# Modulation bias: from a matmul in each chunk to spare partitions of the row buffer

## The chip, the cores and the metric

The kernel runs on one core of a Trainium2 chip. The metric is the device time of one execution in microseconds; the median over runs is compared. TensorE is called PE below, VectorE DVE, ScalarE ACT, GpSimd POOL, and SyncE, which here only issues loads and stores, SP.

## The reference

One layer of a diffusion backbone: 512 latent tokens and 256 context tokens of width 1024, float32. What matters here is the head of the layer, the modulation:

```python
mod_x = (silu(c)     @ w_mod + b_mod)   # 1024 -> 6144: shift, scale, gate, twice
mod_c = (silu(c_ctx) @ w_mod + b_mod)
sh1, sc1, g1, sh2, sc2, g2 = split(mod_x, 6)
hx = rms_norm(x, attn_pre)   * (1 + sc1)  + sh1
hc = rms_norm(ctx, attn_pre) * (1 + csc1) + csh1
```

Then come one q/k/v projection (1024 to 1536), attention in two groups of heads (one windowed, one global, both also over the context), an output projection, and a mixture of 32 experts with 2 of them for each token. `g1`, `sh2`, `sc2` and `g2` are used behind the attention.

## The kernel before, in words

The engines' programs are written out by hand, each in a fixed order, with semaphores between them. The 6144 columns of `w_mod` are worked in 12 chunks (`NMOD`) of 512 columns (`CHUNK`). For chunk `i` these steps follow one another:

- SP loads 2 MB of `w_mod` into one of four buffers `mslot`.
- `mod_chunk(i)` on PE: the stationary operand `spad` holds silu(c) and silu(c_ctx) in two columns of 32, for each of eight slices of 128 rows. Four groups of 32 output partitions take two slices each, so bank 6 of PSUM then holds four partial sums, in partitions 0, 32, 64 and 96 for the latent tokens and in 1, 33, 65 and 97 for the context. A last matmul adds the bias to the first group: stationary is column `i` of the identity over 12 partitions, moving is `bmod`, the bias as 12 rows of 512. It signals `mod_done`.
- `mod_row(i)` on ACT copies bank 6 into the row buffer `modrow` in SBUF (`modrow_ready`).
- `mod_spread(i)` on PE adds the four partial sums and lays the result out: with `modrow` as stationary and a selector of 0 and 1 of two columns (`sel2`) the result becomes columns; for the gates (chunks 4, 5, 10, 11) `selb`, a selector of 128 equal columns, is stationary and the sum goes to all partitions. It signals `modx_done`.
- `mod_take(i)` on DVE puts it away (`modx_taken`).

What PE does around it, in order: chunks 0 and 1 with their spreads; transposes of the first half of the normed tokens (`x_transposes`); chunk 2; the second half; spread 2; chunk 3, spread 3; then the projection in six turns (`project(t)`, order of token tiles 0, 1, context, 2, 3, context). Chunks 4, 5 lie within turn 1 and 8, 9 within turn 4; 6 and 10 behind turns 1 and 4; 7 and 11 behind turns 2 and 5, ahead of the `head_transposes` of the turn before. The transposes wait for DVE's and ACT's work on the heads. Attention, output projection, routing and 16 pairs of experts follow.

ACT first issues twelve loads from its own queue, among them the constants `cst` and the bias, and then makes `spad`. POOL clears `spad` before (`spad_zero`). PE waits for the bias load (`bmod_in`) once, ahead of chunk 0. ACT's squares of the input, POOL's inverse root and the scaling by DVE and ACT (`xn_ready`) come between chunk 0 and the transposes. In the profile, line 436 is the chunk's matmuls, 438 the bias matmul, 857 the copy into `modrow`, 452 and 449 the two kinds of spread, 468 the transposes of the input, 516 the projection, 494 the transposes of the heads, 745 and 801 the matmuls of the experts. Each float32 matmul stands in the trace as two instructions.

Of the kernel before, what the change touches and what calls it, by code (L numbers as in the profile page):

```python
# [20 lines left out]
F32 = mybir.dt.float32  # L21
# [4 lines left out]
ACT = mybir.ActivationFunctionType  # L26
AX = mybir.AxisListType

P = 128
D = 1024  # L30
SEQ, CTX = 512, 256
NT, NC = SEQ // P, CTX // P
# [4 lines left out]
HD = 64  # L37
# [8 lines left out]
CHUNK = 512  # L46
NMOD = 6 * D // CHUNK
CAP = 64
PAIRS = NE // 2
ROUNDS = SEQ // CAP  # L50
SCALE = HD ** -0.5
GRID_W = 64
THETA = 10000.0


CST = {}
_at = 0
for _name, _width in (("ident", P), ("cos", NT * HD), ("sin", NT * HD), ("selb", P), ("sel2", 2),
                      ("iota", CAP), ("rev", EPG), ("half", 8), ("prev", P), ("next", P), ("before", P)):
    CST[_name] = (_at, _at + _width)  # L60
    _at += _width
# [4 lines left out]
def shape_constants():  # L66
    t = np.zeros((P, CST_WIDTH), np.float32)
    i, j = np.arange(P)[:, None], np.arange(P)[None, :]

    def put(name, v):  # L70
        t[:, CST[name][0]:CST[name][1]] = v

    put("ident", (i == j).astype(np.float32))
    axis = HD // 2
    inv = (THETA ** (-np.arange(0, axis, 2, dtype=np.float32) / axis)).astype(np.float32)
    tok = np.arange(SEQ)
    ang = np.concatenate([(tok // GRID_W).astype(np.float32)[:, None] * inv,
                          (tok % GRID_W).astype(np.float32)[:, None] * inv], axis=1)
    cos = np.repeat(np.cos(ang), 2, axis=1).reshape(NT, P, HD)
    sin = np.repeat(np.sin(ang), 2, axis=1).reshape(NT, P, HD)  # L80
    sin[:, :, 0::2] *= -1
    put("cos", cos.transpose(1, 0, 2).reshape(P, -1))
    put("sin", sin.transpose(1, 0, 2).reshape(P, -1))
    put("selb", np.repeat((np.arange(P) % 32 == 0)[:, None], P, axis=1))
    put("sel2", np.stack([np.arange(P) % 32 == 0, np.arange(P) % 32 == 1], axis=1))
    put("iota", np.arange(CAP)[None, :])
    put("rev", EPG - np.arange(EPG)[None, :])
    put("half", -0.5)
    put("prev", np.where(j >= i, 0.0, NEG))
    put("next", np.where(j <= i, 0.0, NEG))  # L90
    put("before", (i < j).astype(np.float32))
    return t


def backbone_layer(nc, x, c, ctx_tok, c_ctx, w_mod, b_mod, attn_pre, attn_post, w_in, a_sink, bq_norm, bk_norm,
                   a_out, b_out, w_out, ffn_pre, ffn_post, w_group, b_group, w_router, b_router,
                   w_gate, w_up, w_down, cst_dram, out):
    KB = 1024
# [4 lines left out]
    def at(name, shape, dt, off):  # L103
        return nc.alloc_sbuf_tensor_at(name, shape, dt, offset=BASE + off)
# [11 lines left out]
    mslot = [at(f"mslot{j}", [P, KD, CHUNK], F32, 16 * KB * j) for j in range(4)]  # L116
# [6 lines left out]
    rope_tmp = [at(f"rope_tmp{g}", [P, 10, HD], F32, (76 + 4 * g) * KB) for g in range(2)]  # L123
    KS = at("KS", [P, KVH, 2, 2 * HD], F32R, 84 * KB)
    gains = at("gains", [P, 10, HD], F32, 88 * KB)
    bmod = at("bmod", [NMOD, CHUNK], F32, 88 * KB + 2560)
    modrow = at("modrow", [P, CHUNK], F32, 88 * KB + 2560 + 2048)
    spad = at("spad", [P, KD, 32], F32, 88 * KB + 2560 + 4096)
    ctx_tmp = at("ctx_tmp", [P, 2, HD], F32, 88 * KB + 2560 + 4096 + 1024)
# [69 lines left out]
    cst = keep("cst", [P, CST_KEPT], F32)  # L199
# [28 lines left out]
    def k_(name):  # L228
        return cst[:, CST[name][0]:CST[name][1]]
# [4 lines left out]
    with ctx:  # L234
        PS = ctx.enter_context(nc.psum_tensor("PS", [P, 8, CHUNK], F32))

        def sem(name):
            return ctx.enter_context(nc.semaphore(name))
# [30 lines left out]
            "scat_done", "acc_added", "mwt_done", "mt_ready", "hid_ready", "hidT_done", "hidT_ready",  # L269
            "yH_ready", "y_split", "shifted", "end_sq", "end_rstd", "end_scaled"))  # L270
        end_ready = [sem("end_first_ready"), sem("end_second_ready")]
        final_added, y_half, bmod_in, sum_ready, ta_ready, ctx_in, xtx_out, xtc_out = map(sem, (
            "final_added", "y_half", "bmod_in", "sum_ready", "ta_ready", "ctx_in", "xtx_out", "xtc_out"))
        last_split, last_scat, row_done, row_taken, wr_ready, mixg_ready, x1_ready, wslot_ready = map(sem, (
# [61 lines left out]
        def mod_slot(i):  # L336

            return i if i < 4 else i % 2
# [83 lines left out]
        def _(pe):  # L422
# [6 lines left out]
            def mod_chunk(i):  # L429

                pe.wait_ge(wmod_in[mod_slot(i)], 16 if i < 4 else 16 * ((i - 4) // 2 + 2))
                if i:
                    pe.wait_ge(modrow_ready, i)
                for kk in range(2):
                    for g in range(4):
                        mm(PS[32 * g:32 * g + 32, 6, :], spad[:, 2 * g + kk, :], mslot[mod_slot(i)][:, 2 * g + kk, :],  # L436
                           start=(kk == 0), stop=(kk == 1 and g > 0))
                mm(PS[0:32, 6, :], ident[0:NMOD, i:i + 1].to_broadcast([NMOD, 32]), bmod[:, :],  # L438
                   start=False, stop=True).then_inc(mod_done, 1)

            def mod_spread(i):

                pe.wait_ge(modrow_ready, i + 1)
                if i:
                    pe.wait_ge(modx_taken, i)
                else:
                    pe.wait_ge(ncol_ready, 1)
                if i // 2 in (2, 5):
                    last = mm(PS[:, 7, :], k_("selb"), modrow[:, :], start=True, stop=True)
                else:  # L450
                    for b in range(4):
                        last = mm(PS[:, 7, 2 * b:2 * b + 2], modrow[:, b * P:(b + 1) * P], k_("sel2"),
                                  start=True, stop=True)
                last.then_inc(modx_done, 1)

# [375 lines left out]
        def _(act):  # L831
# [4 lines left out]
            def spread(v, shape):  # L836
                return v.rearrange("(a n) -> a n", a=1).to_broadcast(shape)

            act.dma_start(bmod[:, :], b_mod[0].rearrange("(i n) -> i n", n=CHUNK)).then_inc(bmod_in, 16)
            act.dma_start(wr[:, :, 0:NG], w_group[0].rearrange("(k p) n -> p k n", p=P)).then_inc(small_in, 16)  # L840
            act.dma_start(wr[:, :, NG:], w_router[0].rearrange("(k p) n -> p k n", p=P)).then_inc(small_in, 16)
            act.dma_start(rbias[:, 0:NG], spread(b_group[0], [P, NG])).then_inc(small_in, 16)
# [10 lines left out]
            def mod_row(i):  # L853
                act.wait_ge(mod_done, i + 1)
                if i:
                    act.wait_ge(modx_done, i)
                fn(modrow[:, :], PS[:, 6, :], ACT.Copy).then_inc(modrow_ready, 1)

            mod_row(0)

# [623 lines left out]
        @block.gpsimd  # L1484
        def _(pool):
            G = nc.gpsimd
            own = [0]
            G.memset(spad[:, :, :], 0.0).then_inc(spad_zero, 1)
            pool.wait_ge(cst_in, 32)

            def inverse_root(n, sums, means, roots, a, b, done):

                G.tensor_scalar(means[:, a:b], sums[:, a:b], 1.0 / n, EPS, ALU.mult, ALU.add).then_inc(pool_own, 1)  # L1493
                own[0] += 1
                pool.wait_ge(pool_own, own[0])
                G.tensor_tensor(roots[:, a:b], means[:, a:b], k_("half")[:, 0:1].to_broadcast([P, b - a]),
                                ALU.pow).then_inc(done, 1)

            pool.wait_ge(in_sq, NT + NC)
            inverse_root(D, ss, ms, rstd, S_IN, S_IN + 6, in_rstd)  # L1500
            for t, ti in enumerate(TURN):
                pool.wait_ge(bsq_ready, t + 1)
                inverse_root(HD, bss, bms, brs, 0 if ti < NT else 8, 10, brstd_ready)

            pool.wait_ge(row_done, 1)
            G.tensor_tensor(wr[:, :, :], wr[:, :, :], modcol[:, 3, 0, :].rearrange("p (k o) -> p k o", o=1).to_broadcast(
                [P, KD, NG + NE]), ALU.mult).then_inc(wr_ready, 1)
            for g in range(2):
                pool.wait_ge(grp_sq, 4 * (g + 1))
                inverse_root(512, ss, ms, rstd, S_GRP + 4 * g, S_GRP + 4 * g + 4, grp_rstd)  # L1510
            for ti in range(NT):
                pool.wait_ge(mix_sq, ti + 1)
                inverse_root(D, ss, ms, rstd, S_MIX + ti, S_MIX + ti + 1, mix_rstd)
                pool.wait_ge(ffn_sq, ti + 1)
                inverse_root(D, ss, ms, rstd, S_FFN + ti, S_FFN + ti + 1, ffn_rstd)
            pool.wait_ge(proj_done[1], NT)
            for ti in range(NT):
                G.memset(acc[:, ti, :], 0.0).then_inc(zeroed, 1)

            G.memset(hid[:, :], 0.0).then_inc(hid_ready, 1)  # L1520
            G.memset(MT[:, :].bitcast(F32), 0.0).then_inc(mt_ready, 1)
            pool.wait_ge(mid_cut, NT)
            G.tensor_tensor(xparts[:, 2, NT - 1, :], rest_tmp[:, :], xparts[:, 1, NT - 1, :],
                            ALU.subtract).then_inc(parts_ready, 1)
            pool.wait_ge(h2t_done, NT)
            G.memset(yH[:, :].bitcast(F32), 0.0).then_inc(zeroed, 1)
            G.memset(yL[:, :].bitcast(F32), 0.0).then_inc(y_split, 1)
            for tiles in ((0, 1), (2, 3)):
                for ti in tiles:
                    pool.wait_ge(end_sq, ti + 1)  # L1530
                    inverse_root(D, ss, ms, rstd, S_END + ti, S_END + ti + 1, end_rstd)
                ti = tiles[0] // 2
                pool.wait_ge(end_scaled, ti + 1)
                G.tensor_tensor(acc[:, ti, :], acc[:, ti, :], x1[:, ti, :], ALU.add).then_inc(end_ready[0], 1)
# [23 lines left out]
```

## Time and profile before

| | us |
|---|---|
| median of 3 runs | 969.12 (968.78 to 970.60) |
| the profiled execution, its own time | 966.69 |
| its span in the trace | 964.5 |
| PE busy | 890.4 |
| DVE busy | 411.3 |
| ACT busy | 256.4 |
| POOL busy | 44.6 |

The span is from the first to the last instruction in the trace; 2.2 us lie around it. Busy times are of one profiled execution. The granted clock of PE over the span was 0.977 of full speed. All starts in the rows below are counted from the start of the span.

### The profile page before, as it was taken

What the parts mean: (1) busy time and instruction counts of PE and PEld (TensorE: products, weight loads), DVE (VectorE), ACT (ScalarE), POOL (GpSimd) and SP (SyncE); (2) the same over time, 40 slices, a digit from 0 to 9 for tenths busy, and PEclk for the clock granted to TensorE, in tenths of its full rate; (3) what the DMA queues carried; (4) which work ended last, traced back from release to release, by engine and by line L of the source; (5) the groups of instructions that cost most, each with busy time, mean ns of one, the idle gap of its engine ahead of it and who ended that gap; (6) DMA issues with size and microseconds to landing.
All of it is one profiled execution on the core that took longest, in us unless ns stands there. A gap on an engine that the chain in (4) does not pass through costs nothing.

```text
span 964.5 us, 13866 instructions
## 1 busy us (share of the span) xinstructions
PE 890.4 (92%) x5299; PEld 470.0 (49%) x5299; DVE 411.3 (43%) x748; ACT 256.4 (27%) x532; POOL 44.6 (5%) x59
## 2 busy tenths in 40 slices
PE   3799999979999999949999999999999999999982
PEld 1443644645566644535555455544555355544531
DVE  0414614666687714363344243332344243333335
ACT  2421311366656533421110111011111111011101
POOL 0001101100000001140000000000000000000004
PEclk9999999999999999968999999999999999999996
DMA  9973414310000072075999999999999999999942
GB/s 325 389 283 128 174 48 158 151 41 1 2 1 1 1 263 85 1 259 194 358 392 393 397 397 391 392 397 397 392 391 397 397 393 390 397 397 393 390 193 87
DMA packets 109096, 246.73 MB, mean 256 GB/s; under 512 B 8404, under 2 KB 8572, under 8 KB 109064
## 3 DMA queue, kind: packets, MB, share of 16 engines
q1 hardware_dynamic: 105664, 244.36, 67.6%
q10 hardware_dynamic: 3400, 1.94, 0.7%
q8 instruction: 20, 0.33, 0.1%
q14 instruction: 12, 0.10, 0.0%
HBM read 244.18 MB, written 2.10 MB: 255 GB/s over the span
## 4 chain that ended last, share of the span: by engine, by line
PE 88%; DVE 3%; DMA 3%; ACT 3%; issue 2%; POOL 1%; SPq 0%; POOLq 0%; ACTq 0%; DVEq 0%
PE PS L745 23%; PE PS L801 12%; PE PS L516 10%; PE PS L721 9%; PE PS L657 6%; PE PS L609 4%; PE PS L733 4%; PE PS L734 3%; PE PS L593 3%; DMA mslot<-in_w_mod 3%; PE PS L436 2%; PE PS L574 2%; ACT Pb L972 2%; PE PS L595 1%; PE PS L438 1%
## 5 line engine op out<-in xcount | busy, mean ns | idle before, releaser
L745 PE MATMUL PS<-slot,xT 128*64 128x512 f32 x1024 | 226.2, 594 | 0.0
L745 PEld LDWEIGHTS PS<-slot,xT 128*64 128x64 f32 x1024 | 71.9, 137 | 142.1 <-issue 142.0
L1413 DVE TENSOR_TENSOR acc<-PS,acc 128x512 f32<-128x512 f32 x128 | 79.4, 683 | 99.6 <-PE PS L734 99.6
L801 PE MATMUL PS<-slot,hidT 128*64 128x512 f32 x512 | 113.4, 595 | 0.8 <-DVE hidT L1423 0.8
L516 PE MATMUL PS<-win,hT 128*128 128x512 f32 (+1 forms) x256 | 100.7, 542 | 0.0
L721 PE MATMUL PS<-M,xparts 128*128 128x128 bf16 x1536 | 93.3, 222 | 1.5 <-DVE M L1387 1.5
L1042 ACT ACTIVATE xT<-PS,modcol 128x128 f32<-128x128 f32 x64 | 24.1, 456 | 260.8 <-PE PS L721 260.8
L721 PEld LDWEIGHTS PS<-M,xparts 128*128 128x128 bf16 x1536 | 89.4, 99 | 5.8 <-issue 5.6
L516 PEld LDWEIGHTS PS<-win,hT 128*128 128x128 f32 x256 | 47.0, 190 | 43.4 <-issue 41.9
L801 PEld LDWEIGHTS PS<-slot,hidT 128*64 128x64 f32 x512 | 35.3, 137 | 66.5 <-issue 64.0
L1428 DVE TENSOR_TENSOR yL<-PS,yH 128x512 fp32r<-128x512 f32 x32 | 22.1, 692 | 102.2 <-ACT yH L1055 100.5
L972 ACT ACTIVATE Pb<-PS,nm 128x768 f32<-128x768 f32 (+2 forms) x64 | 52.4, 818 | 19.2 <-DVE nm L1260 18.6
L733 PE MATMUL PS<-yH,MT 128*128 128x512 f32 x136 | 57.4, 422 | 0.0
L657 PE MATMUL PS<-wout,oT 128*128 128x512 f32 x128 | 56.5, 594 | 0.8 <-ACT oT L950 0.8
L1253 DVE TENSOR_REDUCE mx<-PS 128x1 f32<-128x768 f32 (+2 forms) x64 | 54.5, 852 | 1.1 <-PE PS L578 1.0
L1230 DVE COPY PT<-PS 128x512 f32<-128x512 f32 (+2 forms) x64 | 37.8, 591 | 39.3 <-PE PS L595 39.2
L734 PE MATMUL PS<-yL,MT 128*128 128x512 f32 x136 | 53.5, 393 | 0.0
L1409 DVE TENSOR_REDUCE wslot<-PS 128x1 f32<-128x512 f32 x16 | 11.1, 692 | 90.1 <-PE PS L778 90.1
L609 PE MATMUL PS<-PT,V 128*64 128x512 f32 (+2 forms) x192 | 45.6, 562 | 0.3 <-DVE PT L1230 0.3
L1055 ACT ACTIVATE yH<-PS 128x512 fp32r<-128x512 f32 x32 | 19.1, 598 | 93.7 <-PE PS L801 93.7
L1493 POOL TENSOR_SCALAR ms<-ss 128x1 f32<-128x1 f32 (+2 forms) x15 | 8.0, 533 | 759.1 <-ACT end_junk L1076 518.4
L436 PE MATMUL PS<-mslot,spad 128*32 128x512 f32 x192 | 26.5, 675 | 15.4 <-ACT spad L852 8.3
(202 smaller groups left out, 938.6 us busy)
## 6 DMA issues: line engine op xcount, KB each, us to landing
slot<-in_w_gate SPq DMA_DIRECT2D x128, 512.0 KB, 11.4
slot<-in_w_up SPq DMA_DIRECT2D x128, 512.0 KB, 11.5
slot<-in_w_down SPq DMA_DIRECT2D x64, 1024.0 KB, 12.2
mslot<-in_w_mod SPq DMA_DIRECT2D x12, 2048.0 KB, 9.1
win<-in_w_in SPq DMA_DIRECT2D x3, 2048.0 KB, 20.3
wout<-in_w_out SPq DMA_DIRECT2D x1, 4096.0 KB, 14.1
xin<-in_x SPq DMA_DIRECT2D x1, 2048.0 KB, 14.7
x<-in_x SPq DMA_DIRECT2D x1, 2048.0 KB, 7.9
```

What stands on the lines that cost most here:

```text
L436: mm(PS[32 * g:32 * g + 32, 6, :], spad[:, 2 * g + kk, :], mslot[mod_slot(i)][:, 2 * g + kk, :], start=(kk == 0), stop=(kk == 1 and g > 0))
L516: last = mm(o, hT[:, k, ti * P:(ti + 1) * P], win[:, k, lo:hi], start=(k == 0), stop=(k == KD - 1))
L609: last = mm(PS[64 * hh:64 * hh + 64, 6, q0:q1], V[:, kb, kv * HD:(kv + 1) * HD], PT[pr % 2][:, hh, kb, q0:q1], start=(n == 0), stop=(n == 5))
L657: last = mm(PS[:, 4 + 2 * g + n, :], oT[g][:, k, ti * P:(ti + 1) * P], wout[:, 4 * g + k, n * 512:(n + 1) * 512], start=(k == 0), stop=(k ...
L721: last = mm(PS[:, k // 4, (k % 4) * P:(k % 4 + 1) * P], xparts[:, part, ti, k * P:(k + 1) * P], M[:, ti, :, :].rearrange("p e c -> p (e c) ...
L733: mm(o, lhs, yH[:, half], start=start, stop=False)
L734: mm(o, lhs, yL[:, half], start=False, stop=True).then_inc(done, 1)
L745: last = mm(PS[CAP * e:CAP * (e + 1), 3 + m, :], xT[:, k, CAP * e:CAP * (e + 1)], slot[j][:, e, k % 4, :], start=(k == 0), stop=(k == KD - 1))
L801: last = mm(PS[CAP * e:CAP * (e + 1), 6 + n, :], hidT[:, f, CAP * e:CAP * (e + 1)], down_slot(4 + f // 2)[:, e, f % 2, n * 512:(n + 1) * 512],
L972: fn(Pb[:, u % 4, off:end], S[:, off:end], ACT.Exp, bias=nm[:, u % 8:u % 8 + 1], scale=SCALE, accum_out=rs[:, u:u + 1]).then_inc(p_ready, 1)
L1253: then(V_.tensor_reduce(out=mx[:, u % 2:u % 2 + 1], in_=S[:, off:end], axis=AX.X, op=ALU.max))
L1413: tt(a, PS[:, (5, 6, 7, 0, 1, 5, 6, 7)[s], :], a, ALU.add).then_inc(acc_added, 1)
```

## The change

The bias matmul is gone from `mod_chunk`. The 12 rows of the bias are loaded once into partitions 100 to 111 of `modrow` itself, which the chunk's result does not use. ACT copies only partitions 0 to 97 into `modrow`, so the bias rows stay there for all chunks. The selector of the spread becomes one for each chunk: besides the four partial sums it takes in partition 100 + `i`. For the gates the selector is one column, read 128 times, in place of 128 stored columns. Partitions 96 to 127 of `modrow` are cleared by POOL at the start, ahead of its clearing of `spad`; ACT waits for that (`row_zero`) ahead of the bias load. The tile `cst` shrinks from 850 to 744 columns.

```diff
+BIAS_ROW = 100
-for _name, _width in (("ident", P), ("cos", NT * HD), ("sin", NT * HD), ("selb", P), ("sel2", 2),
+for _name, _width in (("ident", P), ("cos", NT * HD), ("sin", NT * HD), ("sel", 2 * 12),
...
-    put("selb", np.repeat((np.arange(P) % 32 == 0)[:, None], P, axis=1))
-    put("sel2", np.stack([np.arange(P) % 32 == 0, np.arange(P) % 32 == 1], axis=1))
+    sel = np.zeros((P, NMOD, 2), np.float32)
+    for who in range(2):
+        sel[np.arange(who, P, 32), :, who] = 1
+        sel[BIAS_ROW + np.arange(NMOD), np.arange(NMOD), who] = 1
+    put("sel", sel.reshape(P, -1))
...
@@ mod_chunk(i)
                 for kk in range(2):
                     for g in range(4):
-                        mm(PS[32 * g:32 * g + 32, 6, :], spad[:, 2 * g + kk, :], mslot[mod_slot(i)][:, 2 * g + kk, :],
-                           start=(kk == 0), stop=(kk == 1 and g > 0))
-                mm(PS[0:32, 6, :], ident[0:NMOD, i:i + 1].to_broadcast([NMOD, 32]), bmod[:, :],
-                   start=False, stop=True).then_inc(mod_done, 1)
+                        last = mm(PS[32 * g:32 * g + 32, 6, :], spad[:, 2 * g + kk, :],
+                                  mslot[mod_slot(i)][:, 2 * g + kk, :], start=(kk == 0), stop=(kk == 1))
+                last.then_inc(mod_done, 1)
+
+            def sel(i, n):
+                a = CST["sel"][0] + 2 * i
+                return cst[:, a:a + n]
...
@@ mod_spread(i)
-                    last = mm(PS[:, 7, :], k_("selb"), modrow[:, :], start=True, stop=True)
+                    last = mm(PS[:, 7, :], sel(i, 1).to_broadcast([P, P]), modrow[:, :], start=True, stop=True)
                 else:
                     for b in range(4):
-                        last = mm(PS[:, 7, 2 * b:2 * b + 2], modrow[:, b * P:(b + 1) * P], k_("sel2"),
+                        last = mm(PS[:, 7, 2 * b:2 * b + 2], modrow[:, b * P:(b + 1) * P], sel(i, 2),
                                   start=True, stop=True)
...
@@ ACT
-            act.dma_start(bmod[:, :], b_mod[0].rearrange("(i n) -> i n", n=CHUNK)).then_inc(bmod_in, 16)
+            act.wait_ge(row_zero, 1)
+            act.dma_start(modrow[BIAS_ROW:BIAS_ROW + NMOD, :], b_mod[0].rearrange("(i n) -> i n", n=CHUNK)).then_inc(bmod_in, 16)
...
-                fn(modrow[:, :], PS[:, 6, :], ACT.Copy).then_inc(modrow_ready, 1)
+                fn(modrow[0:98, :], PS[0:98, 6, :], ACT.Copy).then_inc(modrow_ready, 1)
...
@@ POOL
+            G.memset(modrow[96:128, :], 0.0).then_inc(row_zero, 1)
+            pool.wait_ge(row_zero, 1)
             G.memset(spad[:, :, :], 0.0).then_inc(spad_zero, 1)
```

## Rows read from the trace of the kernel before

**Rows 1.** The page: busy time of the engines; the chain that ended last, by engine.
```profile
PE 890.4 (92%) x5299; PEld 470.0 (49%) x5299; DVE 411.3 (43%) x748; ACT 256.4 (27%) x532; POOL 44.6 (5%) x59
...
PE 88%; DVE 3%; DMA 3%; ACT 3%; issue 2%; POOL 1%; SPq 0%; POOLq 0%; ACTq 0%; DVEq 0%
```

**Rows 2.** The chain, 26 to 60 us: start, us, what.
```profile
5.12 24.34 DMA mslot<-in_w_mod
...
29.50 3.64 PE PS L436 x16
33.14 0.98 PE PS L438 x2
...
34.15 0.61 ACT modrow L857
...
34.80 1.05 PE PS L452 x8
35.85 4.34 PE PS L468 x24
...
43.02 2.77 PE PS L468 x24
...
51.15 9.12 PE PS L516 x21
```

**Rows 3.** Timeline of PE: start, us, operation, [idle before, releaser].
```profile
14.31 3.64 PE L436 MATMUL PS<-mslot,spad 128*32 128x512 f32 x16 [8.26 <-ACT spad L852]
17.88 1.91 PE L438 MATMUL PS<-bmod,cst 12*32 12x512 f32 x2
...
78.65 1.92 PE L436 MATMUL PS<-mslot,spad 128*32 128x512 f32 x16
80.50 1.04 PE L438 MATMUL PS<-bmod,cst 12*32 12x512 f32 x2
81.47 7.13 PE L516 MATMUL PS<-win,hT 128*128 128x512 f32 x16
```

**Rows 4.** Groups of instructions, 0 to 300 us: the bias matmuls, busy and mean.
```profile
L438 PE MATMUL PS<-bmod,cst 12*32 12x512 f32 x24 | 13.3, 637 | 0.0
```

**Rows 5.** Timelines of ACT, DVE and POOL, first 52 us.
```profile
1.63 0.66 ACTq L839 DMA_DIRECT2D bmod<-in_b_mod  x1
...
12.71 1.28 ACT L852 ACT_TABLE_LOAD   x1 [12.71 <-issue]
...
29.21 2.74 DVE L1127 TENSOR_SCALAR xin<-xin,rstd 128x1024 f32<-128x1024 f32 x4 [6.53 <-POOL rstd L1496]
...
0.72 0.31 POOL L1488 MEMSET spad<- 128x256 f32 x1 [0.29 <-POOLq L1548]
```

**Rows 6.** SP's three loads of `win`: the timeline's row, and times to landing.
```profile
25.80 15.66 SPq L363 DMA_DIRECT2D win<-in_w_in  x3
...
DMA to landing us min/median/max: 20.1/20.3/20.3
```

**Rows 7.** Timeline of all engines around chunk 7, 100 to 125 us.
```profile
113.74 0.42 DVE L1201 TENSOR_TENSOR KS<-pn,KS 128x256 fp32r<-128x256 f32 x1
...
116.31 1.53 PE L494 MATMUL PS<-cst,QS 128*128 128x128 f32 x12
116.42 0.60 ACT L857 ACTIVATE modrow<-PS 128x512 f32<-128x512 f32 x1 [3.32 <-PE PS L438]
```

**Rows 8.** Source views, weight loads: stationary read 128 times (L534), stored columns (L449).
```profile
L534 PEld LDWEIGHTS PS<-wr,modcol x16: 190/190/192, 191.0 to 193.0; 128*128 128x128 f32 x16
...
L449 PEld LDWEIGHTS PS<-modrow,cst x8: 190/190/192, 88.0 to 190.6; 128*128 128x128 f32 x8
```

**Rows 9.** Windows: length, busy of PE, PEld, DVE, ACT, POOL, granted clock, DMA share, GB/s.
```profile
37.00:38.00 1.00, 1.00 (x6) 1.00 (x6) 0.42 (x2) 0.13 (x1) 0.00 (x0) 0.50 1.06 391
...
39.00:40.00 1.00, 1.00 (x7) 0.95 (x5) 0.69 (x1) 0.38 (x1) 0.00 (x0) 0.57 1.06 389
```

**Rows 10.** Windows, the experts: the same columns.
```profile
600.00:800.00 200.00, 200.00 (x1358) 99.66 (x1356) 71.56 (x126) 28.32 (x50) 0.00 (x0) 1.00 1.04 395
```

More of the change, by code:

```diff
@@ L125, in backbone_layer @@
     gains = at("gains", [P, 10, HD], F32, 88 * KB)
-    bmod = at("bmod", [NMOD, CHUNK], F32, 88 * KB + 2560)
     modrow = at("modrow", [P, CHUNK], F32, 88 * KB + 2560 + 2048)
@@ L271, in backbone_layer @@
         end_ready = [sem("end_first_ready"), sem("end_second_ready")]
+        row_zero = sem("row_zero")
         final_added, y_half, bmod_in, sum_ready, ta_ready, ctx_in, xtx_out, xtc_out = map(sem, (
```

## The prediction

> **What bounds the kernel now.** I read the page first. PE is busy for 92% of the span and holds 88% of the chain that ended last [rows 1], so work taken off PE counts wherever PE is not waiting. The change acts between 14 and 195 us only, so the question is where PE waits there, and whether anything later hangs on a clock of its own. The chain from 26 to 60 us shows the first place: a load of `w_mod` (buffer 1) from 5.12 us holds PE until 29.50 [rows 2]. From there the chain is PE, piece after piece, with only ACT's 0.61 us copy of the row and then PE again between. The bias matmul of chunk 1 stands in that chain with 0.98 us, and the timeline shows the same at a chunk inside the projection: bias from 80.50, next matmul from 81.47 [rows 3]. Chunk 0 is different: it runs from 14.31 to 19.79, and PE then has nothing to do but its spread before the load frees it at 29.50.
>
> Behind the projection I looked for what doesn't move with PE. In the experts PE is busy for all of 200 us in 200 us while the DMA engines are as full, at 395 GB/s [rows 10]. Both are near their limit, so an earlier start matters only if it is an earlier start for both. It is: SP starts the experts' loads on signals of PE's attention and output projection (`av_done`, `proj_done`) and of DVE's `x1_ready`, which follows it, and every later load on `slot_used`. Nothing there waits for a fixed time. So what is won by 195 us should reach the end.
>
> **Part 1, the removed matmul.** Twelve of them are 24 instructions [rows 4]. Their mean of 637 ns is no price: neighbours overlap. I take the distance of starts: 81.47 - 80.50 = 0.97 us [rows 3]; the chain's 0.98 of chunk 1 agrees [rows 2]. Bounds: the rows show a pair of projection matmuls of the same width at 7.13/8 = 0.89 us, and the bias pair's own duration of 1.04. The bias pair also changes the shape of the stationary tile twice (to 12x32 and back); without it one change remains, and I take that as being inside the 0.97.
> - Chunk 0: 1.91 us at the slow start [rows 3], worth nothing. What hides it is the load that holds PE until 29.50. It makes ACT's squares of the input, and so the scaled tokens, earlier by that much, which is cover for later.
> - Chunk 1: 0.98. Its copy, spread and the transposes follow at once. The transposes would begin at 35.85 - 0.98 = 34.87, and need the scaled tokens, which DVE finished at 29.21 + 2.74 = 31.95 [rows 5]. They are ready.
> - Chunks 2 and 3: 0.97 each. The projection then would begin at 51.15 - 2.9 = 48.2 and needs the first third of `win`: issued at 25.80, landed 20.3 later, at 46.1 [rows 6]. That leaves 2.1 us. The second and third are issued in the 15.66 us of the same row, some 5.2 apart, while the projection takes 7 us or more for a third; they are further off.
> - Chunks 4, 5, 8, 9 inside the projection: PE goes from the bias straight to the next projection matmul [rows 3], and its spread is done later. 0.97 each.
> - Chunks 6, 7 and 10, 11: here PE goes on to the head transposes, which need DVE's last operation on the heads. For chunk 7 that ended at 113.74 + 0.42 = 114.16, the transposes began at 116.31 [rows 7]. DVE's work began from a projection result that lies ahead of chunk 6, so two bias matmuls, 1.94 us, go out of PE's side and none out of DVE's: the transposes want to begin at 114.37. 0.2 us of the 2.15 is left. So the gain fits, but this is the step closest to failing; a further 0.2 to 0.3 lost at each of the two places of this kind (the second is behind chunk 10 and 11, 70 us later) is the bound. ACT's copies of the next turn stand behind its copy of chunk 7's row at 116.42 [rows 7], which PE's bias released, so they move too.
>
> Sum: 11 x 0.97 = 10.7 us. With the bounds, 11 x 0.89 = 9.8, and 11 x 1.04 = 11.4.
>
> **Part 2, the spread.** Same count, same widths; the bias comes in with the 128 partitions that are read anyway. For the four gate chunks the stationary is now one column read 128 times. The kernel has such a stationary in line 534, and its weight load takes 190 ns, as do the stored columns of line 449 [rows 8]. Cost 0. Cover isn't needed.
>
> **Part 3, ACT's copy** of 98 partitions in place of 128: the free width of 512 stays, and I see no row in which partitions change ACT's time. Taken as 0; a gain would be at most small against its 0.60 [rows 7].
>
> **Part 4, the start.** POOL clears 32 x 512 ahead of `spad`. The clearing of 128 x 256 took 0.31 us [rows 5]; for twice the width I estimate up to 0.62, at least 0.31. It begins at 0.72, so `row_zero` is there between 1.0 and 1.4 us; ACT comes to the bias load at 1.63 [rows 5]. The new wait is therefore met already. `spad` is cleared by 1.8 at the latest and used behind ACT's table load, which begins at 12.71. If the wait did hold ACT, then nine more loads, the table load, `spad` and chunk 0 stand behind it. What covers that: chunk 0 may slip until its row copy, the squares and scaling reach the transposes late, 34.87 against 31.95, that is 2.9 us, and 1.9 more because chunk 0 is shorter by its bias. So 0, between 0 and 0 for any delay under 4.8 us.
>
> **Part 5, fewer constants.** 106 columns x 4 B x 128 partitions = 54 KB less is loaded ahead of the load that frees PE at 29.50. At 391 GB/s [rows 9] that is 0.14 us earlier at most. I take 0 and keep 0.14 as a bound.
>
> **The clock.** PE was granted half of full speed (1.2 GHz of 2.4) in the window 37 to 38 us, and still 0.57 on average in 39 to 40 [rows 9], during transposes only; before the fall it had waited until 29.50, then worked with a gap for the row copy. The same 24 transposes take 4.34 us there and 2.77 in the second half [rows 2]: the fall costs 1.6 us. The bias matmul ran shortly before it, at 33.14. Without it PE is less busy ahead of the fall, so I expect the fall again and don't count on its loss. One such fall more or less is +-1.6 us.
> The Trainium skill (TensorE: Matmul & The Clock Gate, Part 4: PE-mode transpose) says that transposes do not count as activity for the clock as matmuls do. This trace speaks half for it: the clock fell while transposes ran, but it was also back at full speed before chunk 2's matmuls.
>
> **Sum and base.** Against the profiled execution: span 964.5 - 10.7 = 953.8, time 966.69 - 10.7 = 956.0. The runs' median is 2.4 us above that execution, so the median becomes 969.12 - 10.7 = 958.4.
>
> **The rivals.**
> (a) The clock stays down longer. With the bias gone, only chunk 2's matmuls stand between the two halves of transposes; the half level of 37 to 40 us may last over them. Price: chunk 2 at the half level takes 3.64 in place of 1.85 (from 80.50 - 78.65) [rows 2, 3], 1.8 more, and the second transposes 4.34 in place of 2.77, 1.6 more. The gain is 10.7 - 3.4 = 7.3: 961.8. For: the chip fell there once. Against: it came back during transposes alone.
> This is what the rule of that page of the Trainium skill would give, were it to hold in full.
> (b) Part of the gain is eaten by DVE's heads or by `win`: the cover of 0.2 us goes at both places and each loses up to 1 us (one bias matmul), 8.7 left: 960.4. For: the two slacks of 0.2. Against: they are positive.
> (c) The gain doesn't reach the end, because the DMA engines, not PE, set the pace of the experts. For: both are full [rows 10]. Then the experts' time grows by what the loads lack, up to all of the 10.7: 969. Against: PE has no idle time there, and the loads' starts move with PE.
> (d) Slower: the bias load lands late. PE waits for `bmod_in` ahead of chunk 0, and the load now stands behind `row_zero` in ACT's queue. Before, it held nothing at 14.31 although issued at 1.63, so it takes under 12.7 us. It costs from a chunk 0 that starts 4.8 us late, at 19.1, and takes up the whole gain when it starts at 19.1 + 10.7 = 29.8, a landing 28 us after its issue. The load of `w_mod` took 24.34 us under the same traffic [rows 2], but with 2 MB, not 24 KB.
>
> **How the numbers follow.** The full gain, with one fall of the clock more or less: 0.80. (a) 0.08, (b) 0.05, (c) 0.03, (d) and anything like it 0.04. Two runs of this kernel differ by up to 1.8 us, so 0.2% is about what can be told from no change. Faster by more than that: 0.80 + 0.08 + 0.05 = 0.93; same 0.03; slower 0.04. The range: below, 958.4 less 0.7 (1.04 for each bias), 0.14 and the 1.6 of a fall that doesn't come is 956.0, and I take 955.8; above, it reaches to rival (a) with 0.8 for the lower price of a bias, 962.6. That leaves out the rare ends of the first case, and (c) and (d).
>
> **What would show it.** In the trace after: no L438; starts of L436 and the next matmul 1.85 us apart inside the projection; chunk 1 still at 29.4 to 29.5, released by the load; the transposes from 34.9; the projection from 48.2; everything behind the projection 10.7 earlier; no wait of PE ahead of the head transposes of 3 or more tenths of a us; the experts with PE full, and the same length. The prediction is wrong if PE waits for `win` near 48 us, if PE waits for DVE's heads, if the granted clock has more half-speed stretches, or if the experts take longer by what was won.

## The result, and the profile after

| | us |
|---|---|
| median of 4 runs | 952.39 (950.26 to 953.90) |
| the kernel before, 4 runs | 968.95 (966.19 to 970.60) |
| ratio | 0.9838, 95% interval 0.982 to 0.9856 |
| the profiled execution, its own time | 953.90 |
| its span | 951.9 |

The kernel became faster by 16.6 us (13.9 to 17.4 by the interval). The forecast was 10.7 us and 955.8 to 962.6, so the direction was right and the size was not. The two profiled executions differ by 12.6 us of span.

The page of the kernel after, busy times and the chain by engine; PE is 13.0 us less busy than in [rows 1], which is the 24 instructions gone (13.3 us in [rows 4]):
```profile
PE 877.4 (92%) x5275; PEld 468.4 (49%) x5275; DVE 411.3 (43%) x748; ACT 256.5 (27%) x532; POOL 45.2 (5%) x60
...
PE 88%; DVE 3%; ACT 3%; DMA 3%; issue 2%; POOL 1%; SPq 0%; POOLq 0%; DVEq 0%; ACTq 0%
```

Its chain from 26 to 60 us, against [rows 2]. Line 440 is now the chunk, 460 the spread, 476 the transposes, 524 the projection:
```profile
4.96 24.36 DMA mslot<-in_w_mod
...
29.36 3.68 PE PS L440 x16
...
33.06 0.61 ACT modrow L866
...
33.71 1.87 PE PS L460 x8
35.58 5.22 PE PS L476 x24
40.80 2.07 PE PS L440 x16
42.87 2.77 PE PS L476 x24
...
50.05 9.98 PE PS L524 x23
```
The bias matmul is gone from behind chunk 1, but the spread takes 1.87 in place of 1.05 and the first transposes 5.22 in place of 4.34. Of the 2.9 us forecast for the head only 1.1 is there at the projection (51.15 to 50.05). The granted clock says why. The windows of the same stretch, columns as in [rows 9]:
```profile
34.00:35.00 1.00, 1.00 (x6) 1.00 (x7) 0.00 (x0) 0.00 (x0) 0.00 (x0) 0.50 1.06 389
...
37.00:38.00 1.00, 1.00 (x6) 1.00 (x5) 0.69 (x1) 0.39 (x1) 0.00 (x0) 0.50 1.06 389
...
41.00:42.00 1.00, 1.00 (x12) 0.24 (x8) 0.53 (x1) 0.23 (x1) 0.00 (x0) 0.89 1.05 385
```
In both executions chunk 1 itself ran at the half level (1.2 GHz). In this one the half level lasted on until 41 us; in that of before PE was back at full speed for the spread and had the half level again only from 36.4 to 39.9 us.

Behind the head the sum holds. The timeline of PE at chunk 4 shows the distance that [rows 3] let expect, 79.41 - 77.56 = 1.85 us from the chunk straight to the projection:
```profile
77.56 1.92 PE L440 MATMUL PS<-mslot,spad 128*32 128x512 f32 x16
79.41 7.13 PE L524 MATMUL PS<-win,hT 128*128 128x512 f32 x16
```
The step closest to failing held too. In the timeline around chunk 7, as in [rows 7], DVE ends at 111.14 and PE begins at 111.34:
```profile
110.72 0.42 DVE L1210 TENSOR_TENSOR KS<-pn,KS 128x256 fp32r<-128x256 f32 x1
...
111.34 1.53 PE L502 MATMUL PS<-cst,QS 128*128 128x128 f32 x12
```
POOL's new clearing is the estimated price, and off the path (groups of instructions, 0 to 30 us):
```profile
L1497 POOL MEMSET modrow<- 32x512 f32 x1 | 0.5, 520 | 0.3 <-POOLq L1559 0.3
```

The surprise lies at the other end of the kernel. Before, the timeline of PE behind the last expert matmuls reads as follows. Line 824 is two matmuls, four instructions in the trace, that take up `acc` ahead of the last scatters, line 733:
```profile
938.09 0.70 PE L824 MATMUL PS<-acc,cst 128*128 128x512 f32 x1
...
941.23 2.72 PE L824 MATMUL PS<-acc,cst 128*128 128x512 f32 x3 [2.44 <-issue]
...
942.96 1.42 PE L733 MATMUL PS<-yH,MT 128*128 128x512 f32 x1
```
And after:
```profile
929.24 1.98 PE L832 MATMUL PS<-acc,cst 128*128 128x512 f32 x4
931.71 0.50 PE L741 MATMUL PS<-yH,MT 128*128 128x512 f32 x1 [0.48 <-DVE bss L1466]
```
A wait of 2.44 us to which the profile gives no releaser ("issue") is gone, and so is a stretch at the half clock behind it, in which three instructions took 2.72 us. The wait stands between the two instructions of one matmul, where the program waits for no semaphore. From the first score matmul to the experts' last product nothing changed by more than 0.1 us. The change doesn't touch this place.

### The profile page after: what moved, and what is told of

Its sections match the earlier page's. It is cut to its first block, busy times and chain, and to the rows that moved or that the text cites. A ratio compares the mean times of both kernels' runs of the same rounds, so it can differ in the third digit from the quotient of the medians.

```text
span 951.9 us, 13819 instructions
## 1 busy us (share of the span) xinstructions
PE 877.4 (92%) x5275; PEld 468.4 (49%) x5275; DVE 411.3 (43%) x748; ACT 256.5 (27%) x532; POOL 45.2 (5%) x60
## 4 chain that ended last, share of the span: by engine, by line
PE 88%; DVE 3%; ACT 3%; DMA 3%; issue 2%; POOL 1%; SPq 0%; POOLq 0%; DVEq 0%; ACTq 0%
PE PS L753 23%; PE PS L809 12%; PE PS L524 10%; PE PS L729 9%; PE PS L665 6%; PE PS L617 4%; PE PS L741 4%; PE PS L742 3%; PE PS L601 3%; DMA mslot<-in_w_mod 3%; PE PS L440 2%; PE PS L582 2%; ACT Pb L981 2%; PE PS L603 1%; PE PS L583 1%
## 6 DMA issues: line engine op xcount, KB each, us to landing
wout<-in_w_out SPq DMA_DIRECT2D x1, 4096.0 KB, 12.6
```

## The experiments

Each kernel ran some executions beside the kernel before on the same chip. Medians of the same kernel differ between batches by up to 1.7 us (before: 968.58, 966.92, 968.39), so small differences are read from profiles.

**after_again**, the changed kernel unaltered. 

> The changed kernel unaltered, for more executions of both kernels. Theory F (the 3.4 us won between the last expert matmul and the last scatter matmuls hangs on the length of PE's program and is always there): 952 to 953, 16 below before, and in the trace no wait of some 2.4 us of PE at the four matmuls that stand between the experts and the last scatters. Theory C (all that is above 10.7 us is the clock of each execution, which varies): the difference to before falls towards 10.7 with more executions, and the end's wait comes and goes.

Measured: 952.30 (5 runs), before 968.58 (17 runs), ratio 0.9828 (0.9816 to 0.9841). The difference stays at 16.3, and the wait at the end is again absent. This speaks for theory F.

**drop_only**, the matmul and nothing else:
```diff
-                           start=(kk == 0), stop=(kk == 1 and g > 0))
-                mm(PS[0:32, 6, :], ident[0:NMOD, i:i + 1].to_broadcast([NMOD, 32]), bmod[:, :],
-                   start=False, stop=True).then_inc(mod_done, 1)
+                           start=(kk == 0), stop=(kk == 1))
+                last.then_inc(mod_done, 1)
```


> The kernel before without the 12 bias matmuls and nothing else changed: the constants, bmod, its load, ACT's copy and POOL stay as they were. Its output lacks the bias. If removing the matmuls is the whole of the change: same as the changed kernel, 952 to 953. If the smaller constants, the start or the copy had a part in it: slower than the changed kernel by that part. Theory F: no wait at the end. Theory C: a random one.

Measured: 951.39 (5 runs), ratio 0.9828 (0.9815 to 0.9841), as for the changed kernel. The runs of both overlap (950.03 to 953.27 and 949.96 to 953.32). So the smaller constants, POOL's clearing, ACT's narrower copy and the selector cost and give nothing that can be measured. Its profile shows the head as it is when the clock is up by the end of chunk 1; the chain:
```profile
29.55 3.68 PE PS L436 x16
...
34.97 2.68 PE PS L467 x24
...
46.68 13.41 PE PS L515 x31
```
The same 24 transposes take 2.68 us here, 4.34 in [rows 2] and 5.22 in the first profile after.

**matmul_back**, the changed kernel with a matmul of the old shape in each chunk:
```diff
+                mm(PS[0:32, 6, :], ident[0:NMOD, 20:21].to_broadcast([NMOD, 32]), cst[0:NMOD, 0:CHUNK],
+                   start=False, stop=True)
```


> The changed kernel with a matmul of the same shape put back at the end of each chunk, with a stationary of zeros, so the result is the same. Everything else of the change stays. If the matmuls are the whole: same as before, 967 to 969, under theory F with the wait at the end of the kernel back, as PE's program has its old length. Theory C: between 963 and 969, the wait not tied to it.

Measured: 968.51 (12 runs), ratio 1.0003 (0.9989 to 1.0018): the whole gain is undone by the matmuls alone. The wait at the end is back, 2.45 us. In the chain of the head one bias matmul costs 1.85, not 0.97, and the transposes behind it 4.94:
```profile
29.66 3.64 PE PS L440 x16
33.30 1.85 PE PS L444 x2
...
37.69 4.94 PE PS L480 x24
...
53.58 6.54 PE PS L528 x15
```

**pad12** puts the old length of PE's program back without the work:
```diff
             tr(PS[:, 7, 0:40], stage[:, :], ident[0:40, 0:40]).then_inc(cols_done, 1)
+            for j in range(12):
+                mm(PS[0:32, 0, 0:32], ident[0:NMOD, j:j + 1].to_broadcast([NMOD, 32]), ident[0:NMOD, 0:32],
+                   start=True, stop=True)
```


> The changed kernel with 12 small matmuls (12x32 stationary, 32 columns, into a bank that is unused then) at PE's start, in its idle time between 5 and 13 us. PE's program has the length of the kernel before again, at no time on the path. Theory F: the wait at the end is back, 3.4 us slower than the changed kernel, 956. Theory C: no difference to the changed kernel beyond 1 us, and no such wait.

Measured: 955.79 (4 runs, 952.03 to 957.24), ratio 0.9856 (0.9837 to 0.9875), 3.5 us above the changed kernel. Its timeline at the end:
```profile
929.38 0.70 PE L835 MATMUL PS<-acc,cst 128*128 128x512 f32 x1 [0.33 <-issue]
932.31 2.72 PE L835 MATMUL PS<-acc,cst 128*128 128x512 f32 x3 [2.23 <-issue]
```
Twelve small matmuls in the first 13 us of the kernel, where PE is otherwise idle, bring back a wait 900 us later. This part of the gain hangs on PE's program, as theory F says, and theory C (the clock of each execution) falls as its explanation.

**before_pad12**, the same 12 lines in the kernel before. 

> The kernel before with 12 small matmuls more at PE's start, off the path. If the wait at the end hangs on where in PE's program the last instructions lie, a further shift changes it: it goes (965) or grows. If any longer program has it alike: 968.5, with the same 2.4 us wait.

Measured: 964.24 (9 runs), ratio 0.9974 (0.9961 to 0.9987). A longer program is faster, by 2.7 us in the medians and 3.6 in the span (960.9 against 964.5), as the wait has gone:
```profile
938.36 1.98 PE L827 MATMUL PS<-acc,cst 128*128 128x512 f32 x4 [0.39 <-issue]
940.37 0.50 PE L736 MATMUL PS<-yH,MT 128*128 128x512 f32 x1
```
So it is not the length but where the last instructions come to lie. The DMA view has a kind of transfer "instruction". For one microsecond in which PE waits before (938 to 939), and for the one in which PE begins with line 832 in the changed kernel (929 to 930), it shows one each:
```profile
q8 instruction: 1, 0.02, 7.4%
```
```profile
q8 instruction: 1, 0.02, 5.8%
```
As shares of 16 engines for one microsecond these are transfers of 1.18 and 0.93 us. The load comes in both kernels, 0.6 to 0.7 us after the first instruction of line 824 or 832. Only in the one has PE to wait for what lies behind it. In the program this place is not the end of the experts' loop, for the last pair of experts is written out behind the loop. Between that pair and line 824 stands a branch (`pe.If`) over the further rounds, which this input skips: the product of line 745 has the 1024 instructions of 16 pairs and no more.

That PE waits for this load is not named by the view, but the seven profiles with the wait bear it out. Where the load took 0.92 us (pad12, back_late_pad, back_early_pad) the wait was 2.16 to 2.24; where it took 1.15 and 1.18 (matmul_back, before) it was 2.45 and 2.44; where it took 1.32 (before_b, before_c) it was 2.69 and 2.79. In all seven PE went on 1.3 to 1.5 us after the load had ended. That the branch is what starts the load is my reading of the program; no run here took the branch away.

**back_late_pad** and **back_early_pad** put the zero matmul of matmul_back into chunks 4 to 11 or 0 to 3 alone (`if i >= 4`, `if i < 4`), with 4 or 8 small matmuls at the start for the length. 

> The changed kernel with the zero matmul put back in the eight chunks 4 to 11 only, and 4 small matmuls in PE's idle time at the start, so that PE's program has the length of the kernel before and the wait at the end is there. To be set against the changed kernel padded to that length (955.8). If the late chunks cost what their rows show, 8 x 0.97 = 7.8: 963.6. If the 2 us that remain of the difference (12 matmuls cost 12.7 by medians, 10.7 by rows) come from the chunks at the head, no more than that; if they come from the late chunks, 965.6.

> The same with the zero matmul in chunks 0 to 3 only and 8 small matmuls at the start. By rows 3 x 0.97 = 2.9: 958.7. If the remaining 2 us are the half-speed clock at the head, where a bias matmul costs up to 1.85 and moves what follows: 960.7, and the trace shows bias matmuls of 1.85 us, or a head (first matmul of chunk 1 to first projection matmul) longer than 20.5 + 2.9 us.

Measured: 964.42 (12 runs, ratio 0.9968, 0.9956 to 0.9981) and 961.34 (5 runs, ratio 0.9941, 0.9928 to 0.9955). Against pad12 that is 8.6 for the late chunks (7.8 by rows) and 5.5 for the early ones (2.9 by rows). But pad12 had four runs and stood in another batch: by each kernel's distance to the kernel before of its own batch it would be 10.3 and 7.2. The medians price neither group to better than some 2 us. The profiles are closer. From the projection to the first score matmul (timeline, 47.02 to 191.04 in back_late_pad, 49.66 to 185.97 in pad12) the late chunks cost 7.7. In the head (chunk 1 to projection) back_early_pad needs 23.4, against 17.1 to 20.7 without the matmuls, which is 2.7 to 6.3 more by what the clock does. Its chain has the bias matmul of 1.85 us that the expectation asks for:
```profile
33.42 1.85 PE PS L447 x2
```

**warm8** fills PE's idle time ahead of chunk 1:
```diff
                 mod_spread(i)
+                for j in range(8 if i == 0 else 0):
+                    mm(PS[:, 0, 0:512], ident, cst[:, 0:512], start=True, stop=True)
```


> The changed kernel with 8 full matmuls of 128x512 whose result nobody reads, in PE's idle time between the spread of chunk 0 and the load that frees chunk 1. If the head is slow because PE comes to it at the half clock, chunk 1 takes 1.85 in place of 3.64 and the transposes 2.7 in place of 5.2, the head shrinks from 20.5 us to 15 to 17, and the time is 4 us below the changed kernel, 948, unless the wait at the end comes with the 8 matmuls more in PE's program, then 951. If the granted clock does not follow PE's activity there, the head stays at 20.5.

Measured: 952.94 (4 runs), ratio 0.9855 (0.984 to 0.987): not the 948 that was expected, and no faster than the changed kernel in other batches (952.30 to 952.39, ratios 0.9825 to 0.9838). The clock did follow, as the timeline shows: chunk 1 takes 1.92 and not 3.64, and the projection begins at 46.71.
```profile
20.50 8.56 PE L483 MATMUL PS<-cst 128*128 128x512 f32 x16
30.31 1.92 PE L440 MATMUL PS<-mslot,spad 128*32 128x512 f32 x16 [1.25 <-DMA mslot<-in_w_mod]
...
33.86 2.82 PE L476 MATMUL PS<-cst,xin 128*128 128x128 f32 x24
...
46.71 29.40 PE L526 MATMUL PS<-win,hT 128*128 128x512 f32 x64 [0.99 <-DVE hT L1148]
```
The head from chunk 1 to the projection shrank by 4.0 us against after_again, and that was given back: the load that frees chunk 1 landed 1.1 us later (30.3 against 29.2), the clock fell again behind the waits around spread 3 (1.7 us, below), and attention took 1.2 us more, for which I have no reason. Within the head PE also waited 1.0 us for DVE's last step on the tokens. The window, columns as before:
```profile
48.00:50.00 2.00, 2.00 (x4) 0.96 (x3) 0.74 (x3) 2.00 (x5) 0.00 (x0) 0.50 1.05 388
```
The first part of the projection took 29.40 for what takes 27.71 in after_again.

**warm_fill** is warm8 with two more:
```diff
             mod_chunk(3)
-            mod_spread(3)
             pe.wait_ge(xtx_out, KD)
             pe.wait_ge(xtc_out, KD)
+            mm(PS[:, 0, 0:384], ident, cst[:, 0:384], start=True, stop=True)
+            mod_spread(3)
+            mm(PS[:, 0, :], ident, cst[:, 0:512], start=True, stop=True)
```


> The kernel warm8 with two more unread matmuls where PE waits around spread 3. In warm8 PE came to the projection after 16.4 us, but at half speed from about 47.3 to 50.7 us, and the first 64 instructions of it took 29.40 in place of 27.71. If that fall comes from the two waits there, it goes: 1.7 us less than warm8, 951.2. If not: 953, and the fall is still there or lies elsewhere. The load of the first third of win, which landed at 46.6 in warm8, bounds what more there is.

Measured: 950.71 (5 runs), ratio to before 0.9812 (0.9788 to 0.9835); the changed kernel in the same batch 952.35. The fall is gone and the head has a new bound, the load of the first third of `win`, in the timeline:
```profile
44.72 1.10 PE L494 MATMUL PS<-cst 128*128 128x512 f32 x2
46.59 3.70 PE L528 MATMUL PS<-win,hT 128*128 128x512 f32 x8 [0.76 <-DMA win<-in_w_in]
```
By its median this is the fastest kernel of the study, 1.6 us below the changed one, though their runs overlap (950.21 to 952.07 and 950.56 to 954.16). It has only two matmuls, four instructions, fewer in PE's program than the kernel before. Its wait at the end has not gone but has moved on by four instructions, behind the first of the last scatters (line 745 here), and has shrunk to 0.55 us, in the chain:
```profile
927.75 0.50 PE PS L745
928.25 0.55 issue
928.80 0.39 PE PS L746
```
Here too PE goes on 1.4 us after the load of instructions has ended. The place in the program stayed; PE came to it later, after more work and a wait for DVE.

**before_b**, **before_c** and **after_b**: unaltered kernels, for more profiles. 

> The kernel before, unaltered, for another profile. The head (first matmul of chunk 1 to first projection matmul) took 21.65, 21.65, 23.39 and 23.92 us in the four profiles with bias matmuls, and 17.13, 17.13, 20.49, 20.67 and 20.69 in the five without. If the head falls into a few lengths by the clock: 21.6 or 23 to 24 here. If the executions near 970 have something else that is longer, the head stays at 21.6 while the span is 966 or more.

> The kernel before once more, as before_b: the span less the head should be 942.8 in both, with the wait of 2.4 us at the end in both.

> The changed kernel, unaltered: 952.3, and a head of 17.1 or 20.5 to 20.7 us in the profile; the span less the head should be 931 in either case.

Measured: 968.17 (12 runs), 968.00 (12 runs) and 952.35 (5 runs; ratio 0.9825, 0.980 to 0.985). With these, three profiles of each kernel can be cut at the same places, in us:

| profile | projection begins | to first score matmul | to the last experts' last product | to the end |
|---|---|---|---|---|
| before | 51.15 | 143.87 | 736.05 | 33.43 |
| before_b | 53.41 | 143.88 | 735.82 | 33.49 |
| before_c | 51.46 | 143.88 | 737.27 | 32.49 |
| after | 50.05 | 136.18 | 735.99 | 29.68 |
| after_again | 49.65 | 136.18 | 735.88 | 29.69 |
| after_b | 47.08 | 136.31 | 737.23 | 29.68 |
| mean before less mean after | 3.1 | 7.7 | 0.0 | 3.5 |

The wait of 2.16 to 2.79 us at the end is in all seven profiles of the length of the kernel before and in none of the seven of other lengths; warm_fill has the 0.55 above. Of the expectations of the last three, the span less the head was 942.8, 943.0 and 943.2 before (start of chunk 1 to projection taken as head), as expected; after, 931.2, 930.9 and 933.0, where after_b misses the expected 931 by 2. The execution of after_b had 1.4 us more in attention, and that of before_c 1.2 more between first score matmul and last product. In after_b the early clock brought PE to the projection ahead of `win`, the bound that the prediction named, and it waited 0.48 us:
```profile
47.08 3.24 PE L524 MATMUL PS<-win,hT 128*128 128x512 f32 x7 [0.48 <-DMA win<-in_w_in]
```

## Why the prediction was wrong

**What bounds the kernel; the experts follow.** Right. From the first score matmul to the last product nothing changed (0.0 us by the means), with PE and the DMA engines as full as in [rows 10]: the earlier start moved both.

**Part 1, the late chunks.** Right: eight chunks, forecast 7.8, measured 7.7 in three profiles against three. The slack of 0.2 us ahead of the head transposes held behind chunk 7.

**Part 1, the early chunks.** Forecast 2.9 for chunks 1 to 3. Profiles show 3.1 on average, but from 1.1 to 6.3 for single pairs (51.15 to 50.05; 53.41 to 47.08). That the mean lies so near to 2.9 is luck. The price of a bias at full speed was right, but the 0.98 of chunk 1 was one execution's: it was 1.85 in before_b and 1.28 in before_c. And the start of the projection hangs on when the clock comes up, and that differs from one execution to the next: 46.7, 47.1, 47.2, 49.7, 49.8 and 50.1 in the six profiles without those four matmuls and without fillers, 51.0 to 53.6 in those with it in chunks 0 to 3. Chunk 0's bias was worth nothing, as forecast.

**Part 1's sum, and with it "what is won by 195 us should reach the end".** This is the step that failed. I let the sum stop at the removed work and the end stay as it is. The wait of 2.4 us was in the chain of the kernel before:
```profile
938.79 2.44 issue
941.23 2.72 PE PS L824 x3
```
It is called "issue", which means that PE waited for nothing that the profile shows. Such a wait belongs to the place of the instructions in the program, and the change takes 12 matmuls out of that program. It was worth 3.5 us: 2.4 to 2.8 of wait in the three profiles of before, and the slower clock that followed it in two of them. Neither a rival nor the lower bound had it; 958.4 - 3.5 = 954.9 is already outside my range. The other 2.5 us down to the measured 952.39 stay open, as said below.

**Parts 2 to 5.** Right. drop_only, without any of them, is as fast as the changed kernel (951.39 and 952.30).

**The clock.** I expected the fall of 37 to 40 us again. In the profile after it was longer (half level to 41 us), in drop_only and after_b it was absent. "One fall more or less, 1.6 us" was too narrow: the head differs by 3.6 us among the profiles without the matmul (20.7 against 17.1 from chunk 1 to the projection). Rival (a) did not come as it was priced. In the profile after the clock did stay down longer, but chunk 2 took 2.07 us and not 3.64, and the second transposes 2.77 and not 4.34.
Transposes did not keep the clock down: in drop_only and after_b 24 of them ran at full speed. The rule of the Trainium skill (TensorE: Matmul & The Clock Gate, Part 4: PE-mode transpose) that full speed doesn't engage for them is not what these profiles show.

**What stays open.** The profiled executions differ by 14.2 us of span on average, and the table accounts for that. The medians of all executions differ by 16.0 to 16.6. The 2 us between them lie in executions without a profile. More frequent stretches at the half clock with the matmul in would fit. Of the 83 executions of the kernel before in the three batches, 24 had a mean granted clock below 0.970, with a median of 969.7 us against 967.3 for the others, and 9 of the 11 above 970 us are among them; none of the 14 executions of the changed kernel had a clock below 0.970. That goes together, but it doesn't show where in those executions the time went.

## What to carry to other kernels

A wait called "issue" of more than a microsecond, in the middle of work that waits for no semaphore, may be a cost of where the code lies; here it stood behind a branch. Any edit that adds or removes instructions on that engine, wherever it is, may give or take it: put it into the range on both sides, and test it with a few instructions added where the engine is idle. Where a matmul stream begins after a wait for a load, price its first microseconds at both clock levels.

## What the runs showed of the hardware

- Removing or adding 12 matmuls in the first 195 us of PE's program switched a wait of 2.2 to 2.8 us near its end on and off. With two matmuls fewer than the kernel before (warm_fill) it stood four instructions further on and took 0.55 us.
- The wait follows a transfer of kind "instruction" on the DMA engines: transfers of 0.92 to 1.32 us, and PE going on 1.3 to 1.5 us after their end, in eight profiles of eight.
- PE can be brought to 2.4 GHz by unread matmuls in idle time: chunk 1 fell from 3.64 to 1.92 us (warm8). The Trainium skill (TensorE: Matmul & The Clock Gate, Part 1: The HAM clock gate) says that the throttled level is the default and that activity releases it; warm8 and warm_fill agree. In warm_fill the gain ended where the load of `win` became the bound (0.76 us of wait at 46.59).
- The column of the granted clock reads 1.00 where the trace has no record yet: in matmul_back it shows this for 36 to 39 us while 24 transposes take 4.94 us. The durations of like instructions (1.85 or 0.97 for a bias matmul) are the surer sign of the level.
